# A mixture-of-experts layer: the whole down product in rounded parts, a token table in DRAM, up matrices refilled by halves

## The edit

The down product treats both halves of the hidden channels as rounded parts: twelve rounded matmuls in place of two full and six rounded ones. The upper part of the matrix is made by one ScalarE instruction over 2048 columns, into one buffer, and the lower part by one VectorE instruction over 2048 columns. Indices are computed as before for the first 12 steps only. For the later ones a table of 98 x 128 pairs (row to gather, row to scatter) is written to DRAM by 32 indirect DMAs of GpSimd, read back and transposed by TensorE, and GpSimd copies a column of it for each step. The routing weights are stored behind each row of the gathered tensor (1088 columns in place of 1024) and come with the gather. The up matrices are refilled by halves of their rows, each half waiting for its own split, and the load of the down matrix is issued between the halves.

```diff
+FIRST = 3 * U
+XW = D + NE
+VEXP = NE + MAXX
...
-        hf_rows = nc.dram_tensor("hf_rows", (T, D), F32, kind="Internal").ap()
+        hf_rows = nc.dram_tensor("hf_rows", (T, XW), F32, kind="Internal").ap()
+        table = nc.dram_tensor("table", (VEXP * P, 2), F32, kind="Internal").ap()
         routed = nc.dram_tensor("routed", (CHOICES, D), F32, kind="Internal").ap()
...
+            def load_up_half(src, s, g):
+                rows_ = KC // 2
+                for w in range(2):
+                    eng.dma_start(by_matrix(RU[:, s, :])[:, w, g * rows_ * F:(g + 1) * rows_ * F].rearrange("p (c f) -> p c f", c=rows_),
+                                  src[w][:, g * rows_:(g + 1) * rows_, :]).then_inc(up_in[g][s], 16)
 
             def load_up(e, s):
-                for w, (src, landed_up) in enumerate(zip(expert_up(e), (up1_in, up3_in))):
-                    eng.dma_start(by_matrix(RU[:, s, :])[:, w, :].rearrange("p (c f) -> p c f", c=KC), src).then_inc(landed_up[s], 16)
+                for g in range(2):
+                    load_up_half(expert_up(e), s, g)
...
+            eng.wait_ge(xg_zero, 1)
+            eng.wait_ge(wr_in, 32)
+            eng.dma_start(table.rearrange("(p n) a -> p (n a)", p=P), fill).then_inc(wr_in, 16)
             load_up(1, 1)
+            eng.wait_ge(weights, 1)
+            eng.dma_start(hf_rows.rearrange("(t p) n -> p t n", p=P)[:, :, D:XW], ww).then_inc(hf_stored[0], 16)
...
-            def refill_up(e, s, step):
+            def refill_up(e, s, step, g):
                 src = expert_up(e)
-                split = 2 * (step - 1) if isinstance(step, int) else eng.snap((step - 1) * 2)
+                split = 2 * (step - 1) + g - 1 if isinstance(step, int) else eng.snap(step * 2 + (g - 3))
                 eng.wait_ge(up_lo, split)
-                for w, landed_up in enumerate((up1_in, up3_in)):
-                    eng.dma_start(by_matrix(RU[:, s, :])[:, w, :].rearrange("p (c f) -> p c f", c=KC), src[w]).then_inc(landed_up[s], 16)
+                load_up_half(src, s, g)
...
+            with eng.Fori(FIRST // U, NE // U - 1) as i:
                 for s in range(U):
                     e_up = eng.snap(i * U + (s + 3))
                     e_dn = eng.snap(i * U + (s + 1))
-                    refill_up(e_up, (s + 3) % 2, e_up)
+                    refill_up(e_up, (s + 3) % 2, e_up, 0)
                     refill_dn(e_dn, (s + 1) % 2, e_dn)
+                    refill_up(e_up, (s + 3) % 2, e_up, 1)
...
-                eng.wait_ge(up1_in[w], landed(e, s, extra))
-                eng.wait_ge(up3_in[w], landed(e, s, extra))
                 if extra:
                     eng.wait_ge(up_full, e)
                 elif not isinstance(e, int) or e >= 2:
                     eng.wait_ge(up_full, e - 1)
                 for g in range(2):
+                    eng.wait_ge(up_in[g][w], landed(e, s, extra) * 2)
                     act.activation(up_half(uh[w][:, :], g), up_half(RU[:, w, :], g), ACT.Copy).then_inc(up_hi, 1)
                     if g == 0 and lower:
                         lower()
...
             def split_dn(e, s, extra=False):
                 w = 1 if extra else s % 2
                 eng.wait_ge(dn_in[w], landed(e, s, extra))
-                if extra:
+                if not isinstance(e, int) or e >= 1:
                     eng.wait_ge(dn_full, HALVES * e)
-                elif not isinstance(e, int) or e >= 2:
-                    eng.wait_ge(dn_full, HALVES * (e - 1))
-                act.activation(dn_first_hi[w], wdn[w][:, 0, :], ACT.Copy).then_inc(dn_hi, 1)
+                act.activation(dn_hi_part, WD[:, w, :], ACT.Copy).then_inc(dn_hi, 1)
 
             def hidden_evac(e, s):
                 eng.wait_ge(ht_full, e + 1)
                 if not isinstance(e, int) or e >= 2:
                     eng.wait_ge(dn_full, HALVES * (e - 1))
-                act.activation(hid_hi[s % 2], PS[:, 4, 0:P], ACT.Copy).then_inc(ht_evac, 1)
-                act.activation(hTe[:, s % 2, 1, :], PS[:, 4, P:2 * P], ACT.Copy).then_inc(ht_evac, 1)
+                act.activation(hid_hi[s % 2], PS[:, 4, 0:F], ACT.Copy).then_inc(ht_evac, 1)
...
+            def dest(e, s):
 
                 eng.wait_ge(ix_done, 2 * e + 2)
-                if extra:
-
-                    eng.wait_ge(y_evac0, e - 1)
-                    eng.wait_ge(y_evac1, e - 1)
-                    eng.wait_ge(scattered[s % 2], scatters_before(e, s))
-                elif not isinstance(e, int) or e >= U:
-
-                    eng.wait_ge(y_evac0, e - (U - 1))
-                    eng.wait_ge(y_evac1, e - (U - 1))
+                if e >= U:
                     eng.wait_ge(scattered[s % 2], scatters_before(e, s) - 16)
                 r = raw[:, s, :]
                 v.tensor_scalar(ixd[:, s:s + 1], r[:, 2:3], r[:, 0:1], float(NOWHERE), ALU.add, ALU.add).then_inc(dest_done, 1)
-                v.tensor_reduce(wgt[:, s:s + 1], r[:, 3:6], AX_X, ALU.add).then_inc(dest_done, 1)
...
             def hidden_low(e, s):
-                eng.wait_ge(ht_evac, 2 * e + 2)
-                v.tensor_tensor(hid_lo[:, s % 2, :], PS[:, 4, 0:P], hid_hi[s % 2], ALU.subtract).then_inc(ht_lo, 1)
+                eng.wait_ge(ht_evac, e + 1)
+                v.tensor_tensor(hid_lo[s % 2], PS[:, 4, 0:F], hid_hi[s % 2], ALU.subtract).then_inc(ht_lo, 1)
 
             def split_dn_lo(e, s, extra=False):
                 w = 1 if extra else s % 2
                 eng.wait_ge(dn_hi, e + 1)
-                v.tensor_tensor(dn_first_lo[w], wdn[w][:, 0, :], dn_first_hi[w], ALU.subtract).then_inc(dn_lo, 1)
+                v.tensor_tensor(dn_lo_part[w], WD[:, w, :], dn_hi_part, ALU.subtract).then_inc(dn_lo, 1)
...
-            def turn(e, s, first=False, left=U + 1, listed=None):
-                if left > 4:
-                    if isinstance(e, int) and e + 4 >= NE:
-                        one_hot(e + 4, s, *listed[e + 4 - NE])
-                    else:
-                        one_hot(e + 4, s)
-                if left > 3:
+            def turn(e, s, first=False, left=U + 1):
+                early_step = isinstance(e, int) and e < FIRST
+                if early_step and e + 4 < FIRST:
+                    one_hot(e + 4, s)
+                if early_step and e + 3 < FIRST:
                     indices(e + 3, (s + 3) % U)
                 if left > 1:
                     x_lo(e + 1, (s + 1) % U)
+                if early_step and e == FIRST - 3:
+                    table_columns()
                 if not first:
                     hidden_low(e - 1, (s - 1) % U)
                 if left > 1:
                     split_up_lo(e + 1, (s + 1) % U, halves=(0,))
+                if first:
+                    codes()
                 if not first:
                     split_dn_lo(e - 1, (s - 1) % U)
                 if left == 1:
@@ -1594,38 +1640,31 @@
                 act_mul(e, s)
                 if left > 1:
                     split_up_lo(e + 1, (s + 1) % U, halves=(1,))
-                dest(e, s)
-
-            for s in range(U - 1):
-                turn(s, s, first=(s == 0))
+                if early_step:
+                    dest(e, s)
...
             def gather(e, s):
-                eng.wait_ge(ix_done, 2 * e + 2)
                 if not isinstance(e, int) or e >= 2:
                     eng.wait_ge(tx_full, HALVES * (e - 1))
+                    eng.wait_ge(weight_done, e - 1)
+                if isinstance(e, int) and e < FIRST:
+                    eng.wait_ge(ix_done, 2 * e + 2)
+                else:
+                    eng.wait_ge(table_done, 1)
+                    g.tensor_copy(ixg[:, s % 2:s % 2 + 1], tab[:, bass.ds(e, 1)]).then_inc(ix_done, 1)
+                    eng.wait_ge(ix_done, FIRST + 1 + e)
                 eng.sem_inc(pool_ready, 1)
                 g.indirect_dma_start(xg[:, s % 2, :], None, hf_rows,
...
+            def weight(e, s, expert=None, extra=False):
+
+                eng.wait_ge(gathered[s % 2], 16 * (e // 2 + 1) if isinstance(e, int) else (e - s) * 8 + 16 * (s // 2 + 1))
+                if extra:
+                    eng.wait_ge(y_evac0, e - 1)
+                    eng.wait_ge(y_evac1, e - 1)
+                elif not isinstance(e, int) or e >= U:
+                    eng.wait_ge(y_evac0, e - (U - 1))
+                    eng.wait_ge(y_evac1, e - (U - 1))
+                g.tensor_copy(wgt[:, s:s + 1], xg[:, s % 2, bass.ds(D + (e if expert is None else expert), 1)]).then_inc(weight_done, 1)
+                if not isinstance(e, int) or e >= FIRST:
+                    eng.wait_ge(scattered[s % 2], scatters_before(e, s) - (0 if extra else 16))
+                    g.tensor_copy(ixd[:, s:s + 1], tab[:, bass.ds(e + VEXP, 1)]).then_inc(dest_done, 1)
+
...
+            def table_rows(n):
+                t, k = divmod(n, TOPK)
+                eng.sem_inc(pool_ready, 1)
+                g.indirect_dma_start(table, bass.IndirectOffsetOnAxis(ap=codeu[:, n:n + 1], axis=0),
```

(44 more changed lines are left out.)

## What the kernel has to compute

```python
# moe_ffn, hf: (512, 1024), w1, w3: (64, 1024, 256), w2: (64, 256, 1024)
scores = sigmoid(hf @ w_router)              # group-limited choice of 8 of 64
topw = topw / sum(topw) * ROUTE_SCALE        # weights of the 8 chosen
# tokens sorted by expert, in blocks of 128 rows
def expert_block(xb, e):
    return (silu(xb @ w1[e]) * (xb @ w3[e])) @ w2[e]
y_routed = segment_sum(ybuf[dest] * w_sorted, t_sorted)
```

## The kernel as it stood

| | |
|---|---|
| time, median of 3 | 1072.31 us (1071.15 to 1074.74) |
| the profiled execution | 1068.97 us, span 1067.4 us |
| PE (TensorE) busy | 996.9 us, 93% |
| PEld (its weight loads) busy | 750.4 us, 70% |
| DVE (VectorE) busy | 830.9 us, 78% |
| ACT (ScalarE) busy | 686.6 us, 64% |
| POOL (GpSimd) busy | 153.5 us, 14% |
| DMA moved | 290.61 MB, mean 272 GB/s |
| 400 to 600 us, steady steps | PE 198.75, DVE 169.48, ACT 153.49 us of 200; DMA share 0.94, 368 GB/s; granted clock 1.00 |

### One profiled run, no edit

One profiled execution on the slowest core, in us unless ns is written; L12 is line 12 of the kernel. 1 busy time (PEld: TensorE's weight loads), 2 busy tenths in 40 slices (PEclk: granted clock), 3 DMA queues, 4 the chain that ended last, 5 costly groups with the idle time before them and its releaser, 6 DMA issues.

```text
span 1067.4 us, 15388 instructions
## 1 busy us (share of the span) xinstructions
PE 996.9 (93%) x4634; PEld 750.4 (70%) x4635; DVE 830.9 (78%) x1376; ACT 686.6 (64%) x1011; POOL 153.5 (14%) x159
## 2 busy tenths in 40 slices
PE   5999786989988999999999999999999999988896
PEld 4887465877446777777777777777777777766475
DVE  6636889543868788888888888888888888876896
ACT  5323887312136777777777777877877877766546
POOL 1001110000011121221221221221221212211000
PEclk9999999789999999999999999999999999999999
DMA  6422011415037999999998989988998999997871
GB/s 197 165 80 79 22 58 40 197 39 211 7 139 290 352 359 373 378 367 372 381 356 356 364 350 358 362 349 352 344 352 351 347 360 373 391 388 300 348 304 79
DMA packets 69522, 290.61 MB, mean 272 GB/s; under 512 B 22384, under 2 KB 22896, under 8 KB 43376
## 3 DMA queue, kind: packets, MB, share of 16 engines
q1 hardware_dynamic: 50192, 255.54, 62.2%
q0 software_dynamic: 19008, 33.60, 8.3%
q10 hardware_dynamic: 288, 1.05, 0.4%
HBM read 286.97 MB, written 38.80 MB: 305 GB/s over the span
## 4 chain that ended last, share of the span: by engine, by line
PE 36%; DMA 28%; DVE 19%; ACT 9%; issue 5%; SPq 2%; DVEq 0%; ACTq 0%; POOLq 0%
DMA WD<-in_w_dram 24%; DVE ul L1449 6%; ACT uh L931 4%; PE PS L1834 4%; PE PS L1836 4%; PE PS L1835 4%; PE PS L2115 3%; DMA RU<-in_w_dram 3%; PE PS L2094 3%; PE PS L2092 3%; PE PS L2093 3%; SPq L614 2%; PE PS L2188 1%; PE PS L2079 1%; DVE mx L1258 1%
## 5 line engine op out<-in xcount | busy, mean ns | idle before, releaser
L1449 DVE TENSOR_TENSOR ul<-RU,uh 128x2048 fp32r<-128x2048 f32 x132 | 302.0, 2288 | 70.4 <-ACT uh L931 70.4
L931 ACT ACTIVATE uh<-RU 128x2048 fp32r<-128x2048 f32 x132 | 253.6, 1923 | 8.1 <-issue 7.6
L2092 PE MATMUL PS<-ul,xgh 128*128 128x512 f32 x528 | 212.4, 402 | 0.0
L2094 PE MATMUL PS<-uh,xgl 128*128 128x512 f32 x528 | 206.6, 391 | 0.0
L2093 PE MATMUL PS<-uh,xgh 128*128 128x512 f32 x528 | 205.3, 389 | 0.0
L980 ACT ACTIVATE WK<-PS,wgt 128x512 f32<-128x512 f32 x132 | 90.9, 688 | 112.9 <-PE PS L2121 112.9
L1762 POOL DMA_INDIRECT routed<-WK,ixd x66 | 66.8, 1012 | 512.0 <-ACT WK L980 287.7
L2115 PE MATMUL PS<-WD,WK 128*128 128x512 f32 x264 | 134.8, 592 | 3.8 <-issue 1.9
L2094 PEld LDWEIGHTS PS<-uh,xgl 128*128 128x128 f32 x528 | 99.1, 188 | 22.1
L2093 PEld LDWEIGHTS PS<-uh,xgh 128*128 128x128 f32 x528 | 99.4, 188 | 19.2
L2092 PEld LDWEIGHTS PS<-ul,xgh 128*128 128x128 f32 x528 | 99.9, 189 | 18.2
(11 more groups left out here) (293 smaller groups left out, 1625.8 us busy)
## 6 DMA issues: line engine op xcount, KB each, us to landing
RU<-in_w_dram SPq DMA_DIRECT2D x132, 1024.0 KB, 8.4
WD<-in_w_dram SPq DMA_DIRECT2D x66, 1024.0 KB, 12.9
TL<-routed SPq DMA_DIRECT2D x16, 1024.0 KB, 12.8
wraw<-in_w_in_dram SPq DMA_DIRECT2D x20, 512.0 KB, 5.5
wraw<-in_w_out_dram SPq DMA_DIRECT2D x8, 512.0 KB, 3.3
TL<-in_w_ple_gate_dram SPq DMA_DIRECT2D x2, 2048.0 KB, 10.9
h<-in_x_dram SPq DMA_DIRECT2D x4, 512.0 KB, 7.6
swu<-in_ws_dram SPq DMA_DIRECT2D x2, 1024.0 KB, 7.1
```

The lines of the kernel that those rows point to most:

```text
L931: act.activation(up_half(uh[w][:, :], g), up_half(RU[:, w, :], g), ACT.Copy).then_inc(up_hi, 1)
L1449: v.tensor_tensor(up_half(ul[w][:, :], g), up_half(RU[:, w, :], g), up_half(uh[w][:, :], g), ALU.subtract).then_inc(up_lo, 1)
L2092: pe.matmul(up_bank(s % 2), xh, up_cols(ul[w][:, :], c), start=(c == 0), stop=False)
L2094: mm = pe.matmul(up_bank(s % 2), xl, up_cols(uh[w][:, :], c), start=False, stop=(c == KC - 1))
```

## Measured

The kernel now needs 4.7% more time.

The changed kernel takes 1122.84 us (median of 4 runs, 1118.13 to 1133.62) against 1073.53 us (1071.15 to 1076.55) for the kernel before: a ratio of 1.0472, 95% interval 1.039 to 1.0553. The profiled execution took 1133.62 us; it is the slowest of the four, and that of the kernel before (1068.97 us) is quicker than all of its four, so differences read from the two traces add up to more (64.5 us of span) than those of the medians (49.3 us).

What follows compares the result with a forecast made beforehand. It took a slackless chain through ScalarE, VectorE and TensorE to bound the expert steps: 0.71 us more over 64 steps, 45 us, plus perhaps 2 to 5 us at the start, on 1,072 us, gave 1120 us, range 1098 to 1137.

Steps and rivals of the forecast that it cites:

- A chain without slack through ScalarE, VectorE and TensorE sets the step: Expert steps, 9.92 us each: TensorE isn't bound by its own work alone but waits for VectorE's lower down part.
- The lower part grows from 1.22 to 2.29 us, and the step by 0.71: VectorE's lower down part doubles to 128x2048, ending at 8.77 us; the step becomes 10.63 us, 45 us over 64 steps.
- Twelve rounded matmuls are less work than what they replace, but TensorE waits instead: Down product: own work 2.7 us against 3.1 with waits; TensorE gains 0.4 but idles over a microsecond before the lower products.
- ScalarE's wider split fits beside VectorE's 2.29 us: Down matrix split on ScalarE: doubles from 1.06 to about 1.9 us, just fitting beside VectorE's 2.29.
- The table costs 2 to 5 us at the start: Start of the kernel: 32 GpSimd table writes and the wait for stored weights cost perhaps 2 to 5 us, otherwise off the chain.
- The halves and the new order let the down matrix land earlier: Weight loads in the expert steps: refills by halves and the new order bring the down matrix earlier; no size given.
- The strongest other way: Expert steps: engines drift, VectorE's down part is ready in time, TensorE sets about 9.45 us, 1042 us total; chance faster 0.10.

## Looking back

### Why the prediction of 1120 us came out, and which of its terms did not

The change made the kernel slower, 1122.8 us against 1073.5. The main cause is the wider lower part of the down matrix on VectorE, for which TensorE waits: the steady step grew from 9.92 to 10.47 us, some 35 us over 64 steps, and TensorE's idle time before the matmuls that need the lower part from 7.3 to 52.4 us. With the whole new down product alone put into the kernel before (the wider lower part, ScalarE's wider split, the twelve rounded matmuls), the kernel took 1115.2 us against 1076.2, so 39 us where the whole change costs about 49. Not all of the 39 is the lower part: the steady step was 10.49 us there, but the mean was 10.79, as the down matrix also came late at times. The second cause is the crowding of the table's writes on GpSimd, some 24 us in the first nine steps of the profiled execution.

1. *A chain without slack through ScalarE, VectorE and TensorE sets the step.* Right. In the changed kernel every link starts within 0.1 us of the one before: the up half's split at 604.11, its lower part at 606.08, the down matrix's lower part at 608.29, TensorE at 610.63, the next step at 612.35. With the same work on every engine but the lower part handed over in two pieces, steps of 9.4 us appeared.

2. *The lower part grows from 1.22 to 2.29 us, and the step by 0.71.* Right in mechanism, the size of the term was off: the steady step grew by 0.55 (9.92 to 10.47), the mean by 0.52 (10.06 to 10.58). The forecast had the lower part ready at 8.77 us of the step and 1.8 us for the rest. Measured were 608.29 + 2.29 - 601.88 = 8.70 and, from TensorE's start at 610.63 to the next step at 612.35, 1.72. Over 64 steps the term is 64 x 0.55 = 35 us, not 45. The Trainium skill states in "VectorE: DVE Perf Modes", section "Walkthrough: the 8-slice pipeline in each mode", that an fp32 `tensor_tensor` stays at the base rate. The trace agrees: 1024 columns more cost 2.29 - 1.22 = 1.07 us, nearly as much as the first 1024.

3. *Twelve rounded matmuls are less work than what they replace, but TensorE waits instead.* Right. Its busy time fell by 6.4 us over the whole kernel; its wait for the lower part is 1.27 us in the step shown, where it was 0.53 before.

4. *ScalarE's wider split fits beside VectorE's 2.29 us.* Right: it ended at 607.85, VectorE was free at 608.37. Nor did its one buffer in place of two cost anything that shows: all of the 7.5 us in which ScalarE stood idle before this split were waits for the load of the matrix.

5. *The table costs 2 to 5 us at the start.* This step failed. The first nine steps grew from 92.0 to 120.7 us in the profiled executions; with the new down product alone they took 96.4, so some 24 us there belong to the table's writes. Six writes, a gather, a scatter and a copy filled 14.6 us of GpSimd, more than a step of 10.5, so gathers were issued late and TensorE stood still for them. With 3 writes a step and the table used from step 16 the nine steps took 96.9 us, with 6 writes and the same switch 122.2 us; the two kernels took 1111.6 and 1124.7 us. From issue to landing the gathers took no longer with 6 writes (7.7 us in the median against 10.0, from 320 to 440 us); they were issued later. The prediction counted the writes and never summed GpSimd's turn.

6. *The halves and the new order let the down matrix land earlier.* Right in a step of 10.5 us: 10.3 us from issue to landing in the median (500 to 700 us) against 12.6 with the old order and the same down product. The mean step was 0.2 us shorter (10.79 to 10.58), though the indices had moved as well. Not right in a shorter step: with the old down product put back into the changed kernel the matrix took 15.1 us to land, in the kernel before 13.2. The same bytes keep the DMA engines longer, though: the hardware queue's share is 62.2% of 1067.4 us before and 64.4% of 1131.9 us after, 664 to 729 us, with 50192 packets become 69984. With the old refills and the new down product it is 678 us, with the halved refills and the old down product 720; whether the smaller packets or their order does it was not tried. With the old down product put back into the changed kernel the steps averaged 10.21 us, not 10.06, and ScalarE waited 39.1 us of 200 for the up matrices.

7. *The strongest other way, a step of 9.45 us and 1042 us if VectorE had the lower part ready in time.* The step exists: 9.40 to 9.44 us with the lower part in two pieces. The time does not: the mean stayed at 10.20 us and the kernel took 1109.2, with the DMA engines busy at a share of 0.98 and ScalarE waiting 36 us of 200 for weights. The wait was the first limit, not the only one.

So the mechanism of the forecast held for the step, but that the sum came within 3 us of the measured time was luck: about 10 us too much on the step and some 20 too little on the table cancelled. These shares are rough, as they come from an execution of 1133.6 us where the median is 1122.8, against one of 1069.0 where the median before is 1073.5; 35 us on the steps and 24 on the table are more than the 49 us between the medians. The parts don't add up either: the down product alone costs 39 us, everything else alone 31 (1107.3 against 1076.2), together 47 to 49. Part of the waits for weights hides in the waits for VectorE: from 500 to 700 us ScalarE waited 39.1 us for the up matrices with the old down product put back, and 0.9 us in the changed kernel. What the 4.3 us behind the last up product are made of was not tried; with the new down product alone that stretch is nearly as long (1114.7 - 1014.6 = 100.1 us, before 96.2).

### What to carry to other kernels

When work moves from one engine's instruction to a wider one of another, look at where in the chain the wider one stands: here VectorE was 78% busy and freed of its index work, yet 1.07 us more in front of a waiting TensorE cost half a microsecond in each of 64 steps. Sum the whole turn of a "free" engine before giving it small jobs; GpSimd at 14% busy had no room for six more indirect writes of 1 to 3 us in a step of 10.5. And before shortening a chain, read the DMA share behind it: at 0.92 to 0.97, as here, the next limit was near. With the lower part handed over in two pieces single steps got shorter by a full microsecond, and the mean by 0.4.

### What the runs showed of the hardware that was not expected

GpSimd's small instructions, where they begin while VectorE is in a subtraction with two SBUF inputs, are held until it has finished. Engines VectorE and GpSimd of the changed kernel, in order:

```profile
340.29 2.29 DVE L1493 TENSOR_TENSOR ul<-RU,uh 128x2048 fp32r<-128x2048 f32 x1 [0.95 <-ACT uh L970]
340.82 2.61 POOL L1830 DMA_INDIRECT table<-WK  x1 [0.30 <-issue]
342.50 2.28 DVE L1509 TENSOR_TENSOR TS<-WD,LS 128x2048 fp32r<-128x2048 f32 x1
343.73 1.89 POOL L1830 DMA_INDIRECT table<-WK  x1 [0.30 <-issue]
...
349.17 1.28 DVE L1486 TENSOR_TENSOR xgl<-PS,xgh 128x512 fp32r<-128x512 f32 x2
349.73 0.98 POOL L1830 DMA_INDIRECT table<-WK  x1 [0.30 <-issue]
...
351.02 1.06 POOL L1800 DMA_INDIRECT WK<-hf_rows,ixg  x1 [0.30 <-issue]
351.63 2.29 DVE L1493 TENSOR_TENSOR ul<-RU,uh 128x2048 fp32r<-128x2048 f32 x1 [0.85 <-ACT uh L970]
352.08 1.87 POOL L1813 COPY wgt<-WK 128x1 f32<-128x1 f32 x1
```

A copy of one column, 0.20 us when alone, took 1.87 and ended at 353.95, when the VectorE instruction had ended at 353.92. A write of 0.97 us took 2.61 and ended at 343.43, 0.85 us after the up half's lower part (342.58). Beside L1486, one of whose inputs is in PSUM, it took 0.98, and the gather that began at 351.02, before VectorE's instruction, took 1.06 and was not held. The Trainium skill states the sharing in "GPSIMD Engine Reference", section "8. Key points": GpSimd shares its SBUF interfaces with VectorE, with contention when VectorE runs a two-port mode or has two SBUF inputs. The trace agrees, and shows the size: 1.6 to 1.7 us for an instruction in these rows, the whole rest of the other engine's instruction. The 32 writes took 1.47 us each in the mean, not 0.97, and 1.33 with the old, narrower lower part put back; the copies of a weight column took 1.28 and 0.60 us in the mean. So the wider one also lengthens GpSimd's turn.

Second, TensorE's granted clock fell behind the waits for gathers. The windows of the changed kernel (the numbers behind the busy times are the clock, DMA share and GB/s):

```profile
380.00:390.00 10.00, 4.85 (x21) 3.35 (x19) 6.62 (x6) 4.08 (x5) 8.92 (x6) 0.95 0.97 250
390.00:400.00 10.00, 6.03 (x25) 5.22 (x26) 3.00 (x6) 4.59 (x5) 7.70 (x10) 0.54 0.79 269
400.00:410.00 10.00, 10.00 (x54) 8.45 (x53) 8.60 (x12) 7.39 (x10) 8.56 (x5) 1.00 0.73 179
```

After a stretch with TensorE busy for 4.85 of 10 us the clock was 0.54, for the most part the lower level of 1.2 GHz, and a stretch later it was back at 2.4 GHz. So a late gather is paid for a little longer than it lasts: the eight transposes behind the wait that ended at 422.96 took 1.97 us, where those of the steady step at 602.11 took 1.04.
